# The second feed-forward's down product with tokens stationary and plain fp32 weights as a 512-wide moving side, its closing norm taken by rows

## What was changed

In down1 the two sides of the product change places. The 128 tokens of z1 for one f become the stationary side and the raw fp32 weights the moving side, in two matmuls of 512 columns (output channels 0 to 511 into bank 4, 512 to 1023 into bank 5). Both operands are plain fp32, so neither z1 nor the weights of down1 are split. The result has tokens on the partitions. The closing norm therefore sums the squares along the free side (ScalarE, with a running sum), VectorE adds the two halves, ScalarE takes the root, VectorE the reciprocal; ScalarE scales the lower 512 columns and VectorE the upper, each with one factor per token; TensorE transposes the eight 128x128 tiles back to channels on partitions, and VectorE does the eight scaled additions straight from PSUM. The raw place of a down1 unit is now free when PE has read it, so SP's load of the unit ten later waits for PE there.

```diff
-                    wait_lo(sp, u - DEEP)
+                    if UNITS[u - DEEP]["name"] == "down1":
+                        sp.wait_ge(unit_done, u - DEEP + 1)
+                    else:
+                        wait_lo(sp, u - DEEP)
...
             def split(u):
-                if u >= N_UNITS:
+                if u >= N_UNITS or UNITS[u]["name"] == "down1":
                     return
...
-                act.wait_ge(zl_done if j else prod_done, NPASS + f - 1)
+                act.wait_ge(prod_done, NPASS + f - 1)
...
+            act.wait_ge(unit_done, N_UNITS)
+            for half in range(2):
+                A(cg[half][:], PS[:, 4 + half, :], ACT.Square, accum_out=soft[:, half, 0:1]).then_inc(y_squared, 1)
+            act.wait_ge(y_summed, 1)
+            A(soft[:, 3, 0:1], soft[:, 2, 0:1], ACT.Sqrt, scale=1.0 / D, bias=eps_t[:]).then_inc(y_root, 1)
+            act.wait_ge(y_inverse, 1)
+            A(y_tok[:, 0], PS[:, 4, :].rearrange("p (a b) -> p a b", b=P), ACT.Copy, scale=soft[:, 4, 0:1]).then_inc(y_low, 1)
...
-                if x["j"] == 0 and f:
-                    zl(NPASS + f - 1, z1_hi[:, f - 1], z1_lo[:, f - 1], OWN)
                 if x["j"]:
-                    product(NPASS + f, OWN)
+                    dve.wait_ge(silu_done, NPASS + f + 1)
+                    dve.wait_ge(val_tap, 2 * (NPASS + f) + 2)
+                    TT(z1[:, f], cg[f % 2][:, 0:OWN], cv[f % 2][:, 0:OWN], ALU.mult).then_inc(prod_done, 1)
+            dve.wait_ge(y_squared, 2)
+            TT(soft[:, 2, 0:1], soft[:, 0, 0:1], soft[:, 1, 0:1], ALU.add).then_inc(y_summed, 1)
+            dve.wait_ge(y_root, 1)
+            nc.vector.reciprocal(soft[:, 4, 0:1], soft[:, 3, 0:1]).then_inc(y_inverse, 1)
+            dve.wait_ge(y_inverse, 1)
+            TS(y_tok[:, 1], PS[:, 5, :].rearrange("p (a b) -> p a b", b=P), soft[:, 4, 0:1], 1.0, ALU.mult, ALU.mult).then_inc(y_high, 1)
+            for k in range(KT):
+                dve.wait_ge(y_turned, k // 2 + 1)
+                STT(y1[:, k, 0:OWN], PS[:, k // 2, k % 2 * OWN:(k % 2 + 1) * OWN], mod[1][:, 0, 40 + k:41 + k],
+                    h[:, k, Q0 + 1:Q0 + 1 + OWN], ALU.mult, ALU.add).then_inc(f_updated, 1)
...
-                for part, w in enumerate((w_high, w_low)):
-                    for n in range(KT):
-                        last = MM(last_sums(n), w[:, n, :], z1_both[:, f], start=(f == 0 and part == 0 and n % 2 == 0),
-                                  stop=(f == FT - 1 and part == 1), skip_group_check=True)
+                pe.wait_ge(arrived, 16 * times)
+                pe.wait_ge(prod_done, NPASS + f + 1)
+                for half in range(2):
+                    last = MM(PS[:, 4 + half, :], z1[:, f], raw[:, 4 * half:4 * half + 4], start=(f == 0), stop=(f == FT - 1))
```

More of the change, by code:

```diff
@@ L234, with split_numbers @@
 SPLIT_AT, SPLIT_BEFORE = split_slots()
+def split_numbers():
+    done, numbers = 0, []
+    for x in UNITS:
+        done += x["name"] != "down1"
+        numbers.append(done)
+    return numbers
+SPLIT_NO = split_numbers()
 def split_upto(u):
@@ L330, in backbone @@
         t1 = sb("t1", [P, KT, NQT], F32, rZ + 3 * narrow)
+        y_tok = sb("y_tok", [P, 2, 4, P], F32, rZ + 3 * narrow)
         assert 4 * narrow <= z_size
@@ L427, in backbone @@
         pv_done, o_stored, o_hi, o_lo = sem("pv_done"), sem("o_stored"), sem("o_hi"), sem("o_lo")
-        y_joined, centre1 = sem("y_joined"), sem("centre1")
-        f_scaled, f_updated, stored = sem("f_scaled"), sem("f_updated"), sem("stored")
+        centre1, y_squared, y_root, y_inverse, y_summed, y_low, y_high, y_turned = (sem(n) for n in ("centre1", "y_squared", "y_root", "y_inverse", "y_summed", "y_low", "y_high", "y_turned"))
+        f_updated, stored = sem("f_updated"), sem("stored")
         def col(name, n):
@@ L453, in wait_lo @@
         def wait_lo(eng, u):
-            eng.wait_ge(lo_ready, u + 1)
+            eng.wait_ge(lo_ready, SPLIT_NO[u])
         def wait_out(eng, u):
@@ L984, in _ @@
                     if f == FT - 2:
-                        zh1(FT - 1)
                         warm_roots(5)
@@ L1016, in split @@
                 nt, (hi, lo) = UNITS[u]["nt"], parts_of(u)
-                dve.wait_ge(hi_ready, u + 1)
+                dve.wait_ge(hi_ready, SPLIT_NO[u])
                 TT(lo[:, 0:nt], raw[:, 0:nt], hi[:, 0:nt].bitcast(F32), ALU.subtract).then_inc(lo_ready, 1)
@@ L1931, in _ @@
                     continue
-                u, f, (w_high, w_low) = x["u"], x["f"], parts_of(x["u"])
-                wait_lo(pe, u)
-                pe.wait_ge(zl_done, NPASS + f + 1)
-                for part, w in enumerate((w_high, w_low)):
-                    for n in range(KT):
-                        last = MM(last_sums(n), w[:, n, :], z1_both[:, f], start=(f == 0 and part == 0 and n % 2 == 0),
-                                  stop=(f == FT - 1 and part == 1), skip_group_check=True)
-                last.then_inc(unit_done, 1)
-            ones_sum(lambda k: t1[:, k, 0:OWN], lambda k: pe.wait_ge(squared_in, KT * 6 + k + 1), OWN, 0, averaged)
+                f = x["f"]
+                raw, arrived, times = raw_of(x["u"])
+                pe.wait_ge(arrived, 16 * times)
+                pe.wait_ge(prod_done, NPASS + f + 1)
+                for half in range(2):
+                    last = MM(PS[:, 4 + half, :], z1[:, f], raw[:, 4 * half:4 * half + 4], start=(f == 0), stop=(f == FT - 1))
+                last.then_inc(unit_done, 1)
+            for k in range(KT):
+                if k % 4 == 0:
+                    pe.wait_ge(y_high if k else y_low, 1)
+                last = nc.tensor.transpose(PS[:, k // 2, k % 2 * OWN:(k % 2 + 1) * OWN], y_tok[:, k // 4, k % 4], ident)
+                if k % 2:
+                    last.then_inc(y_turned, 1)
 def shape_constants():
```

17 lines of the change are left out of this document (1 added, 16 removed).

## The program it belongs to

```python
def rms_norm(x, g):
    y = xf * lax.rsqrt(jnp.mean(xf * xf, axis=-1, keepdims=True) + EPS)
    return y * g

def conv_ffn(h, w_up, conv_w, conv_b, w_down):       # D = 1024, FFN_DIM = 2816
    z = depthwise_conv(h @ w_up, conv_w, conv_b)     # width 3
    gate, val = jnp.split(z, 2, axis=-1)
    return (jax.nn.silu(gate) * val) @ w_down

f = conv_ffn(rms_norm(h, norm_g[i, 2]) * (1.0 + sc2) + sh2, ffn_w_up[i], ffn_conv_w[i], ffn_conv_b[i], ffn_w_down[i])
h = h + g2 * rms_norm(f, norm_g[i, 3])
```

## The kernel as it stood

| | |
|---|---|
| median of 3 runs | 1228.36 us |
| the profiled execution | 1231.64 us, of which 1229.9 us is the span of its slowest core (core 0) |
| spans of the 8 cores in it | 1221.7 to 1229.9 us |
| PE busy over the span | 1089.7 us, 89% |
| DVE busy | 955.7 us, 78% |
| ACT busy | 584.1 us, 47% |
| transfers | 189.83 MB, mean 154 GB/s |

### One profiled run, no edit

The page is one execution under the profiler, slowest core; times in us unless marked ns, Lnnn a source line. Parts: engine busy times, 40 slices in busy tenths (PEclk is TensorE's granted clock), DMA queues, the critical chain, the costliest instruction groups (busy, mean ns, idle before and its releaser), DMA issues.

```text
span 1229.9 us, 19114 instructions; the slowest of 8 cores (1221.7 to 1229.9 us)
## 1 busy us (share of the span) xinstructions
PE 1089.7 (89%) x7438; PEld 998.4 (81%) x7438; DVE 955.7 (78%) x1806; ACT 584.1 (47%) x1006; POOL 15.5 (1%) x27
## 2 busy tenths in 40 slices
PE   6999999878989999998989869999876878599995
PEld 3788997477788998898889859999876867599995
DVE  4669999679888998966685668777678452789996
ACT  4332222154534344446564547645535464466663
POOL 0000000000000000000000000000000031000000
PEclk7799999588899999998999899999988988899998
DMA  9676668853233433334234325565532140457760
GB/s 291 220 227 219 223 226 292 270 172 116 106 103 101 125 125 109 107 103 145 95 103 142 114 87 171 172 187 174 157 115 84 56 168 2 144 175 260 259 208 18
DMA packets 46105, 189.83 MB, mean 154 GB/s; under 512 B 5184, under 2 KB 6464, under 8 KB 39744
## 3 DMA queue, kind: packets, MB, share of 16 engines
q1 hardware_dynamic: 46016, 188.62, 47.4%
HBM read 188.07 MB, written 0.52 MB: 153 GB/s over the span
## 4 chain that ended last, share of the span: by engine, by line
DVE 41%; PE 41%; ACT 10%; issue 4%; DMA 3%; SPq 1%; DVEq 0%; ACTq 0%
PE PS L1566 20%; DVE w_lo L1018 9%; DVE even L1221 4%; ACT w_hi L632 4%; DVE odd L1221 4%; PE PS L1939 3%; DVE even_c L1247 3%; DVE odd_c L1247 3%; PE PS L1634 3%; PE PS L1635 3%; PE PS L1671 2%; PE PS L1644 2%; DMA ada_early<-adastream 2%; DVE cv L1336 1%; DMA ada_slot<-adastream 1%
## 5 line engine op out<-in xcount | busy, mean ns | idle before, releaser
L1566 PE MATMUL PS<-a_both,w_hi 128*128 128x258 f32 (+1 forms) x1728 | 395.1, 317 | 32.9 <-DVE w_lo L1018 29.1
L1018 DVE TENSOR_TENSOR w_lo<-raw,w_hi 128x1024 fp32r<-128x1024 f32 (+1 forms) x218 | 261.7, 1202 | 104.3 <-ACT w_hi L632 103.9
L1566 PEld LDWEIGHTS PS<-a_both,w_hi 128*128 128x128 f32 x1728 | 296.6, 193 | 44.5 <-DVE w_lo L1018 39.3
L1566 PE MATMUL PS<-a_both,w_lo 128*128 128x258 f32 (+1 forms) x864 | 265.6, 313 | 0.0
L632 ACT ACTIVATE w_hi<-raw 128x1024 fp32r<-128x1024 f32 (+1 forms) x218 | 224.0, 1032 | 31.6 <-PE PS L1566 21.0
L1566 PEld LDWEIGHTS PS<-a_both,w_lo 128*128 128x128 f32 x864 | 165.3, 193 | 0.3
L1566 PE MATMUL PS<-z_hi,w_hi 128*128 128x386 f32 (+1 forms) x352 | 110.5, 317 | 5.8 <-DVE w_lo L1018 3.2
L1566 PE MATMUL PS<-z_hi,w_lo 128*128 128x386 f32 (+1 forms) x352 | 108.8, 312 | 0.0
L1566 PE MATMUL PS<-z_lo,w_hi 128*128 128x386 f32 (+1 forms) x352 | 102.0, 312 | 0.4 <-DVE z_lo L1340 0.4
L1566 PEld LDWEIGHTS PS<-z_hi,w_hi 128*128 128x128 f32 x352 | 67.3, 191 | 8.6 <-DVE w_lo L1018 5.6
L1221 DVE SCALAR_TENSOR_TENSOR even<-zp_l,vec_sb,even 128x388 f32<-128x388 f32 x120 | 74.2, 618 | 0.0
(11 more groups left out here) (275 smaller groups left out, 2021.6 us busy)
## 6 DMA issues: line engine op xcount, KB each, us to landing
raw<-wstream SPq DMA_DIRECT2D x222, 512.0 KB, 4.0
ada_slot<-adastream SPq DMA_DIRECT2D x44, 1024.0 KB, 7.9
raw<-wstream SPq DMA_DIRECT2D x32, 448.0 KB, 3.3
ada_early<-adastream SPq DMA_DIRECT2D x4, 1024.0 KB, 19.8
xin<-xg SPq DMA_DIRECT2D x4, 676.0 KB, 9.0
h<-xh SPq DMA_DIRECT2D x1, 2584.0 KB, 16.6
out<-y SPq DMA_DIRECT2D x4, 128.0 KB, 1.9
vec_sb<-vec SPq DMA_DIRECT2D x1, 421.5 KB, 12.5
```

Of the source, the lines that this page charges most:

```text
L1018: TT(lo[:, 0:nt], raw[:, 0:nt], hi[:, 0:nt].bitcast(F32), ALU.subtract).then_inc(lo_ready, 1)
L1566: last = MM(PS[:, b + i, 0:n], w[:, k, :], mv(k)[:, c:c + n], start=start, stop=stop)
```

## A guess before measuring

VectorE was taken to bound core 0, PE core 4 at clock 0.81. Core 4's gains, 0.4 periods, 0.6 start and 2.9 closing norm, gave span 1221.9, less 1.54: 1220.4, said as 1220 us; range 1208 to 1225.

## On the chip

The edit saved 1.5% of the run time.

The kernel after takes 1212.15 us (median of 4 runs, 1211.76 to 1212.49), the kernel before 1228.36 us in the same comparison: a ratio of 0.985, with a 95% interval of 0.981 to 0.989. The forecast was 1220: its direction was right and its gain 8 us too small. What came is rival B, which had 1211.6. The spans of the profiled execution of after (1211.76 us) say why (span and mean granted clock).

A forecast was written before the change was run, and what follows sets the result against it.

The forecast's parts named there:

- rival B: Last stage: no core is throttled for long, so the time is 1211.6 us; chance 0.34.
- VectorE bound on core 0, at 6.11 us: Last stage before the change: VectorE sets core 0's period of 6.11 us at full clock, PE needing 5.74.
- The pass of 0.427 us, the unit of 1.71 at full clock and 2.11 at 0.81: New down product on PE: 0.427 us per 512-column pass, four passes a unit, 1.71 us against 1.90, or 2.11 against 2.13.
- Rival E: Down product: fp32 passes do not overlap at 512 columns, each needing its own weight load; 1235 us, chance 0.06.
- The chain of 5.69 us: Last stage at full clock: a chain through ScalarE and VectorE from join to join sets 5.69 us, PE's own period 5.55.
- Start 1.1, end 4.8 with a wait of 2.0: Core 0's stage: gains 1.1 us ahead of the first join and 4.8 at the end, PE waiting 2 for the last product.
- The closing norm 8.5: Closing norm after the last down unit: 8.5 us instead of 11.35, a gain of 2.9.
- Rival D: All cores at 0.81 and the closing norm gains nothing, its hand-offs costing as much: 1226.9 us, no change; chance 0.05.
- Loads at nothing: SP's weight loads in the stage: later waits are hidden by depth, costing nothing, though the needed rate rises to 275 GB/s.
- The sums: Whole kernel: core 0 at full clock gains 16.8 us, span 1213.1; core 4 at 0.81 gains 3.9, span 1221.9.
- A: The forecast: some cores, the slowest among them, run the last stage at 0.81 again; 1220.4 us, said as 1220; chance 0.46.
- Rival C: Last stage: all cores at 0.81, by the rule that a current limit slows a whole die; 1224.0 us, chance 0.09.

The follow-up runs named there:

- cover: Kernel after with one VectorE subtraction moved behind the gate's join and ScalarE's weight copy behind the value's centre tap: 1206.9 and 1207.8 us at full clock.
- after_again: Kernel after rerun without any edit: 1210.2, 1210.7 and 1213.0 us at full clock, 1219.5 and 1220.8 with a slow pair.
- plain_ups: best_warm with the last stage's up units in plain fp32 too, without splits: 1197.7 and 1199.4 us at full clock, 1216.7 to 1219.3 with a slow pair.
- wide128: Kernel after with the down product in eight matmuls of 128 columns instead of two of 512: 1216.8 and 1218.5 us, both with a slow pair.
- best_warm: cover plus an earlier first square in the closing norm and four constant matmuls before the transposes; with its rerun 1207.6 to 1208.9 us at full clock.

## Review

### Why the prediction was right and wrong

- **VectorE bound on core 0, at 6.11 us:** shown. With the splits back the period is 6.10 and 13 of the 17 us are gone again.
- **The pass of 0.427 us, the unit of 1.71 at full clock and 2.11 at 0.81:** right. Twelve passes run 5.31 us where four run 1.88, so (5.31 - 1.88)/8 = 0.429 each; at 0.81 the unit is 0.39 longer (2.27). Rival E is out: passes overlap even where each has its own load and a pace of 0.11 us.
- **The chain of 5.69 us:** measured 5.68, with the idle of 0.62 behind the gate's join where it was expected. The cover run shows that it is this chain: broken, it gives PE's 5.55 back. PE's 5.55 and the 6.38 at 0.81 (measured 6.37) held as well.
- **Start 1.1, end 4.8 with a wait of 2.0:** the first join came 1.14 us earlier behind the norm, the wait was 1.84. The last unit ran 1.95, close to the 1.88 of the others.
- **The closing norm 8.5:** 8.0. The squares with their sums took 1.3 us where 1.6 was taken, the eight additions 2.16 where 2.4 was; the other pieces (0.76 of the hand-offs, 0.74 of the scaling, 0.72 until the first addition, 2.36 behind the last) came within 0.15 of theirs. Rival D is out: the norm gained 3.3 us.
- **Loads at nothing:** the trace of after shows no wait of PE, ScalarE or VectorE for a transfer in the stage, at 272 to 288 GB/s up to 1170 us where 275 was estimated.
- **The sums:** core 0 at full clock was to gain 16.8 us. The medians at full clock fell by 17.0 (1228.8 to 1211.8), and the stage on its own by 17.6: 16.4 from the first join to the end, and 1.1 ahead of it. A core at 0.81 was put at a span of 1221.9 and a time of 1220.4; the two executions took 1219.5 and 1220.8. That this time fits is partly luck. The span of the profiled one is 1217.7, 4.2 us under the sum: its stage gained 5.0 us where 3.9 was taken (146.1 on core 4 before, 142.2 on core 0 here, and the 1.1), and its core had come to the stage 3.1 us sooner than core 4 had. The time was right because 1.54 us had been taken off the span, for the profiled execution of before was 3.28 above its median, while the profiled executions of before and of after_again took 1.7 and 1.8 us more than their spans.
- **The step that failed is the choice between A and B.** A read the 0.81 of cores 4 and 5 as something that the kernel has. It was a draw of one execution out of many, of which the kernel before hides the outcome, since its full-clock pace (6.11 us with a cold end) and its pace at 0.81 (6.40) give nearly the same time. One profile could not tell this, and the argument "the up units that run there are unchanged" was none for a second draw. By the prediction's own sign (a clock row of 1.00 on every core in the stage) the forecast was wrong; the result lies in its range because the range took in B. After the change the paces lie 0.69 us apart (6.37 and 5.68), the stage takes 142.2 us or 129.7, and the draw shows in the time: about 1212 without a pair, 1220 with one here, and more where the pair drawn reaches the stage late.
- **Rival C and its rule:** the Trainium skill (TensorE: Matmul & The Clock Gate, Part 1: The HAM clock gate) has the limit of 13/16 take a whole die once three of its cores run dense matmuls. The runs agree on the value and not on the extent: all eight cores run this stage alike, and the low clock came in neighbouring pairs (0 and 1, 2 and 3, 4 and 5, 6 and 7), in the profile above with core 2 of the same die at 1.00 beside it.

Open is what decides whether a pair is taken. Frequency differed between kernels (28 of 48 for before, 2 of 9 for after, 5 of 7 for plain_ups), but for before alone it differed as much between chips (14 of 25, 4 of 12, and 10 of 11 on the chip of after_again), so no form of the kernel is shown to draw it more or less.

### What to carry to other kernels

Where a core's clock differs from its neighbours' in one profile, look at it in several executions before a forecast hangs on it, and compare two kernels among executions of one clock. A stage with two engines almost full has a third limit in the hand-offs between them: when work leaves one, ask what that work had been covering, and move other work into the hole (here 4.5 us at full clock for a change of order alone). Plain fp32 with no splits can be worth more by what it takes off the engines beside TensorE than by its own passes.

### What was not expected of the hardware

- A weight load of 0.19 us follows the one before it after 0.11 to 0.12 us (wide128), so that sixteen passes of 128 fp32 columns take 1.95 us where four of 512 take 1.88.
- The spells at 0.81 came to both cores of a neighbouring pair or to neither: in the executions counted both cores of a pair had a mean clock of 0.928 or less (75 pairs), or both had 0.930 or more. In the traces a spell lasted 120 us or so, about as long as the dense stretch it fell in (1080 to 1200 us on core 0 of after_again, 575 to 700 on core 2 of wide128).
- At the end of the stage the clock can fall to its lower level in an idle of 2.8 to 3.0 us, but need not: eight transposes behind 2.8 us of idle took anything from 1.09 to 1.97 us, by core and execution, and a down unit behind 2.98 took 3.65 instead of 1.95. With four matmuls in the gap the transposes took 1.09 or 1.10 on all 24 cores of best_warm, best_warm2 and plain_ups.
